# Filler taps rearranged and a sum of squares moved to GpSimd in a two-layer gated DeltaNet and Conformer trunk

### Which function is being tuned?

```python
def hybrid_mixer(h, ...):
    proj = h @ w_in
    ...
    qkv = silu(causal_depthwise_conv(qkv, qkv_conv_w))          # 4 taps
    ...
    o = gated_delta_chunked(q, k, v, g, beta)                    # 8 heads, WY form, a scan over chunks
    o = rmsnorm(o, head_norm) * silu(g_out)
    y_a = o @ w_a_out
    val, gt = split(glu)
    c = val * sigmoid(gt)
    c = causal_depthwise_conv(c, dw_conv_w) + dw_conv_b          # 31 taps
    c = silu(rmsnorm(c, conv_norm))                              # mean of squares over all channels
    y_b = c @ w_b_out
    merged = sigmoid(gate_a) * y_a + sigmoid(gate_b) * y_b
    return merged @ w_o
```

### What was edited?

LATE falls from 8 to 6: two steps of each head's long convolution are done in the head itself instead of the next one, and the two late taps fewer are those ahead of level 0. At the last level the list of fillers grows by three taps. In the recurrence the filler ahead of VN is left out for chunks 1 and 2 and stays for chunk 3. The seven sums of squares of the gate head go from VectorE to GpSimd, which does them between and behind its issues of weight transfers, and VectorE's places for them hold taps or nothing.

```diff
-LATE = 8
+LATE = 6
...
                     end = CONV - LATE if dense else CONV
-                    tap, late, summed = [0], [CONV - LATE], [1]
+                    tap, late = [0], [CONV - LATE]
...
-                    def c_sum():
-
-                        m = summed[0]
-                        summed[0] += 1
-                        dve.wait_ge(cf_done, l * 8 + (m + 1))
-                        if m > 1:
-                            dve.wait_ge(csq_done, l * 7 + (m - 1))
-                        tt(csum[:, :], csum[:, :], csq[m % 2][:, :], ALU.add).then_inc(csq_done, 1)
...
                     behind = [("l", "a", "l", "c"), ("oF", "t", "ohi", "t", "olo", "t"), ((0, 0), "t", (0, 1), "t", (0, 2)),
                               ("t", "t", "t", "t", "t"), ((1, 0), "t", (1, 1), "t", (1, 2)),
-                              ("t", "t", (2, 0), "t", (2, 1), "t", (2, 2))]
+                              ("t", "t", "t", "t", (2, 0), "t", (2, 1), "t", (2, 2), "t")]
...
                         put(behind[lv])
-                        if not dense and lv == 4:
-                            c_sum()
...
-                    for _ in range(LATE - 4):
+                    if dn:
+                        late_tap()
                         late_tap()
                     for lv in range(LEVELS):
                         level(lv)
...
                                 pe_(f"p{c}")
                                 stt(out=R[:, :], ...)
-                                put("t" if dense or c == 1 else "s")
+                                fill(c == 3)
                             pe_(f"vn{c}")
                             ts(VN[:, :], ...)
                             put(("tt", "gt", "tt", "")[c])
                             if c < NC - 1:
                                 pe_(f"os{c}")
                                 ...
-                                put("t" if dense else "s")
+                                fill()
                         fill(CONV)
-                        if not dense:
-                            c_sum()
...   (GpSimd)
+                def c_sum(m):
+
+                    pool.wait_ge(cf_done, l * 8 + (m + 1))
+                    if m > 1:
+                        pool.wait_ge(csq_done, l * 7 + (m - 1))
+                    tt(csum[:, :], csum[:, :], csq[m % 2][:, :], ALU.add).then_inc(csq_done, 1)
+
-                def head(Rd, G, c0, rn, before=True):
+                def head(Rd, G, c0, rn, before=True, gates=False):
...
                         lo(Rd, G, c0 + t + 4)
+                        if gates:
+                            for m in ((1,), (2, 3), (4, 5), (6,))[t]:
+                                c_sum(m)
...
-                head(Rt, Gh + 12, 0, l * 8 + 7)
+                head(Rt, Gh + 12, 0, l * 8 + 7, gates=True)
+                c_sum(KT - 1)
                 square_sum(l * 8 + 7)
```

More of the change, by code:

```diff
@@ L1433, in put @@
                                 late_tap()
-                            elif x == "s":
-                                c_sum()
                             elif x == "c":
```

### What does the profiler show before the change?

One profiled execution on the slowest core, in us unless ns is written; L12 is line 12 of the kernel. 1 busy time (PEld: TensorE's weight loads), 2 busy tenths in 40 slices (PEclk: granted clock), 3 DMA queues, 4 the chain that ended last, 5 costly groups with the idle time before them and its releaser, 6 DMA issues.

```text
span 2780.7 us, 35971 instructions
## 1 busy us (share of the span) xinstructions
PE 2720.4 (98%) x13088; PEld 2264.8 (81%) x13088; DVE 1600.8 (58%) x2503; ACT 1129.8 (41%) x1866; POOL 288.9 (10%) x254
## 2 busy tenths in 40 slices
PE   7999999999999999999999999999999999999999
PEld 6888877878887888888888888787888878888887
DVE  5554357878885355554345543678788843455532
ACT  3322337666663233332222222566566532332221
POOL 1000011212111020000000000211122200100000
PEclk9999999999999999999999999999999999999999
DMA  4333336756654333333333333567666553233332
GB/s 143 104 93 96 97 84 146 110 120 142 122 129 99 94 88 98 98 99 92 99 99 92 97 98 87 114 119 114 124 126 129 122 95 94 77 112 98 92 99 67
DMA packets 478045, 292.53 MB, mean 105 GB/s; under 512 B 12053, under 2 KB 462741, under 8 KB 477941
## 3 DMA queue, kind: packets, MB, share of 16 engines
q1 hardware_dynamic: 462964, 236.63, 33.8%
q0 software_dynamic: 14976, 54.53, 10.3%
HBM read 234.51 MB, written 2.10 MB: 85 GB/s over the span
## 4 chain that ended last, share of the span: by engine, by line
PE 89%; DVE 4%; DMA 3%; ACT 2%; issue 1%; POOL 0%; SPq 0%; DVEq 0%; POOLq 0%; ACTq 0%
PE bank L439 87%; DMA raw<-in_w_in 2%; DMA w_lo<-raw 1%; PE bank L631 1%; PE bank L579 1%; ACT w_hi L808 0%; DVE w_lo L1131 0%; DMA prow<-in_qkv_conv_w 0%; DVE mg_lo L1617 0%; PE bank L667 0%; ACT w_lo L814 0%; DVE qa L1265 0%; DVE g_lo L1147 0%; DVE NT L1489 0%; DVE hf L1563 0%
## 5 line engine op out<-in xcount | busy, mean ns | idle before, releaser
L808 ACT ACTIVATE w_hi<-raw 128x1024 fp32r<-128x1024 f32 x448 | 471.1, 1054 | 643.2 <-PE bank L439 620.3
L1131 DVE TENSOR_TENSOR w_lo<-raw,w_hi 128x1024 fp32r<-128x1024 f32 x344 | 423.2, 1231 | 513.8 <-ACT w_hi L808 513.8
L439 PE MATMUL bank<-h_hi,w_hi 128*128 128x512 f32 x1504 | 589.4, 392 | 12.2 <-DVE sqb L1272 6.2
L439 PE MATMUL bank<-h_lo,w_hi 128*128 128x512 f32 x1504 | 587.0, 390 | 0.0
L439 PE MATMUL bank<-h_hi,w_lo 128*128 128x512 f32 x1504 | 586.9, 390 | 0.0
L439 PE MATMUL bank<-g_hi,w_hi 128*128 128x512 f32 x928 | 384.0, 414 | 8.6 <-DMA w_lo<-raw 6.2
L439 PE MATMUL bank<-g_hi,w_lo 128*128 128x512 f32 x928 | 379.5, 409 | 0.0
L439 PE MATMUL bank<-g_lo,w_hi 128*128 128x512 f32 x928 | 370.7, 399 | 0.0
L439 PEld LDWEIGHTS bank<-h_hi,w_hi 128*128 128x128 f32 x1504 | 283.4, 188 | 73.5 <-issue 8.0
L439 PEld LDWEIGHTS bank<-h_hi,w_lo 128*128 128x128 f32 x1504 | 283.3, 188 | 59.3
L439 PEld LDWEIGHTS bank<-h_lo,w_hi 128*128 128x128 f32 x1504 | 283.5, 188 | 58.5
(11 more groups left out here) (253 smaller groups left out, 3450.9 us busy)
## 6 DMA issues: line engine op xcount, KB each, us to landing
raw<-in_w_in SPq DMA_DIRECT2D x128, 512.0 KB, 8.4
w_lo<-raw POOLq DMA_DIRECT2D x104, 512.0 KB, 5.7
raw<-in_ffn_w_gate SPq DMA_DIRECT2D x88, 512.0 KB, 3.8
raw<-in_ffn_w_up SPq DMA_DIRECT2D x88, 512.0 KB, 3.8
raw<-in_ffn_w_down SPq DMA_DIRECT2D x64, 512.0 KB, 4.0
raw<-in_ffn_w_down SPq DMA_DIRECT2D x32, 384.0 KB, 3.4
raw<-in_w_a_out SPq DMA_DIRECT2D x16, 512.0 KB, 3.9
raw<-in_w_b_out SPq DMA_DIRECT2D x16, 512.0 KB, 4.0
```

The source lines that it names most:

```text
L439: return nc.tensor.matmul(o, a, b, start=start, stop=stop, **kw)
L808: nc.scalar.activation(w_hi[c % SLOTS][:, :], raw[c % SLOTS][:, :], ACT.Copy).then_inc(hi_done, 1)
L1131: tt(w_lo[c % SLOTS][:, :], raw[c % SLOTS][:, :], w_hi[c % SLOTS][:, :].bitcast(F32), ALU.subtract).then_inc(lo_v, 1)
```

### What were the times without the change?

| | us |
|---|---|
| median of 3 runs | 2782.51 |
| runs | 2782.36 to 2785.32 |
| profiled execution, its time | 2782.51 |
| profiled execution, its span | 2780.7 |
| TensorE matmul busy | 2720.4 (98%) |
| TensorE weight load busy | 2264.8 (81%) |
| VectorE busy | 1600.8 (58%) |
| ScalarE busy | 1129.8 (41%) |
| GpSimd busy | 288.9 (10%) |

### Did it help?

The kernel now needs 1.2% more time.

| | before | after |
|---|---|---|
| median, us | 2782.44 | 2818.19 |
| runs, us | 2780.65 to 2785.32 | 2813.31 to 2824.18 |
| profiled execution: time / span, us | 2782.51 / 2780.7 | 2813.21 / 2811.4 |
| TensorE matmul busy, us | 2720.4 | 2727.9 |
| VectorE busy, us | 1600.8 | 1606.3 |

Here both kernels have four runs, so the median before differs a little from that of the three runs above. The kernel became slower: the ratio is 1.012, 95% interval 1.0103 to 1.0138, that is 29 to 38 us. Forecast were 2804 us, 2790 to 2814.

The account below looks back on a forecast made before the run. TensorE was taken to bound the time where the change acts, so only its new or removed waits count: 2782.5 + 26 - 2.4 - 2, about 2804 us, range 2790 to 2814.

Parts of the forecast that it names:

- the step that held: Ahead of the first VN in each head: three added taps, 1.98 us, make TensorE wait 1.64 us; 16 heads, 26 us.
- The forecast's other way: TensorE has unseen other work between VN and its use, hiding the taps; only the gate's 2.4 us goes: 2780 us.
- 0.15 us counted as slack: Between VN's end and TensorE's weight load: 0.15 us of slack, beside VectorE's 0.19 us idle ahead of VN.
- a tap ahead of each later VN: In the recurrence: one tap taken away ahead of each later VN, where TensorE was not waiting, so no gain.
- The step that failed: Gate heads: same three added steps as elsewhere; sums of squares on GpSimd free ScalarE, removing 2.4 us of TensorE's waits.
- The gate's wait: TensorE's waits in two places for a gate that ScalarE made late: 2.4 us, taken as removed.
- Waits for XT and the weights: TensorE's waits for XT (10.2 us) and weights by DMA (6.2 us): shrink by 2 us, as longer heads give transfers time.

### Why the prediction named the right direction and too small a time

**The main cause, and the step that held.** The kernel is slower above all because three more taps (steps of the long convolution on VectorE) stand ahead of the first VN, the step of the recurrence that TensorE loads next as weights. The forecast said that they would overrun VectorE's slack of 0.34 us and stop TensorE for 1.64 us in each head. Ordinary heads grew from 49.03 to 50.67 us, 1.64 us, in 14 heads: 23.0 us of the slowdown. With the rearranged taps alone the kernel took 2802.62 us against 2781.87 us. With the smaller LATE alone, where the two extra taps fall into empty places at the end of the recurrence, it took 2784.33 us, within what can be measured. So the cost is the place of the taps and not their number: they were taken from stretches where TensorE wasn't waiting and put into the one with almost no slack. The forecast's other way, that TensorE has other work to hide the taps, is out: it waited for VN in all 16 heads. That the figure fits to a hundredth is in part luck. Of the 0.15 us counted as slack between VN's end and its load, 0.05 us remained in the trace after (725.66 to 725.71 us), which would have made 1.69 us. The forecast also took away a tap ahead of each later VN, while chunk 3 keeps its own; that changes nothing in the sum.

**The step that failed.** The forecast gave the two gate heads (the last head of each layer, beside which TensorE works on the gates) the same 1.64 us, and saw in the move of the sums of squares to GpSimd only a gain, the 2.4 us by which ScalarE had been late with a gate. That GpSimd's additions could slow VectorE was put at nothing. The gate heads grew by 8.24 and 8.57 us, measured from VectorE's copy into XT, ahead of the head's six levels, to its first reading of the statistics behind the head: 16.8 us in place of 3.3 - 2.4 = 0.9 us. The cause is GpSimd's additions, which hold VectorE up: ten taps took 13.04 us beside five sums, and 6.71 us with the taps rearranged in the same way and the sums left on VectorE: 6.33 / 5 = 1.27 us for each sum. That is as long as a whole sum takes by itself (1.28 us). With the sums alone moved, the kernel took 2791.19 us instead of 2781.87 us, although the wait for the gate was gone. With the additions cut to an eighth of their columns in the changed kernel, the ten taps fell back to 6.9 us and the time to 2799.38 us. Its gate heads were 0.50 and 0.49 us longer than before the change, 1.0 us together, close to the 0.9 us of the forecast. So the additions were what the forecast lacked there: 15.8 of the 16.8 us.

The Trainium skill, "SBUF — State Buffer", section "Who interferes with whom", says that a VectorE instruction with two inputs in SBUF contends with a GpSimd instruction that reads SBUF. Its section "Summary: rules for kernel authors" says that the one that comes second blocks until the first is done. The tap reads `c_raw` and `cacc`, both in SBUF; the trace agrees, with 1.27 us lost by VectorE for each sum.

**What the long wait cost on top.** The ten taps hold up VN and so TensorE for 7.5 us in a gate head, and behind that wait TensorE started again at a granted clock of 0.50, the lower of its two levels (1.2 GHz). From the first matmul with VN to that with the next R took 4.24 us in the first layer and 4.59 us in the second. With the small additions, where the wait was 1.4 us and the clock 1.00, the same matmuls took 2.91 us. That is 1.33 and 1.68 us lost to the clock, 3.0 of the 16.8 us, and it accounts for the 0.33 us by which the second gate head grew more than the first. For this too the costs of the two moves can't just be added: in a gate head the taps alone cost 1.55 us and the sums alone 4.65 us, together 6.2 us; with both it is 8.24 us in the first layer. Ten taps in a row ahead of the first VN also meet five sums; with the sums alone moved, two sums fell beside the seven taps ahead of it.

**The gate's wait.** TensorE's waits for a late gate, 2.4 us in all, vanished as forecast, but they lay in the gate heads, which still grew.

**Waits for XT and the weights.** TensorE's waits for XT (VectorE's copy ahead of a head's levels) and for weights by DMA were forecast to shrink by 2 us, as heads that take longer give transfers more time. In the profiled executions they fell from 16.4 to 9.5 us, 6.9 us. The direction fits: they came to 10.0 us with the rearranged taps alone and 12.7 us with the small additions, where heads take longer too, and to 15.1 us with the smaller LATE alone and 16.8 us with the sums alone moved. These are single executions, and the runs of one kernel spread over 8 to 17 us, so that the size of this term stays open.

**The sum.** For the ordinary heads, the gate heads and these waits, 14 x 1.64 + 16.8 - 6.9 = 32.9 us, against 30.7 us between the two profiled executions; 2 us remain without a name. Put with the gate heads as measured, the forecast's own sum would have been 2782.5 + 23.0 + 16.8 - 2 = 2820 us.

**What the trace before had to say.** Right behind the gate head's statistics an addition of GpSimd lay beside a subtraction of VectorE with two inputs in SBUF. In the timeline of the kernel before:

```profile
834.69 1.30 POOL L1734 TENSOR_TENSOR attn<-attn,NT 128x512 f32<-128x512 f32 x1 [5.23 <-ACT attn L1062]
...
835.42 1.65 DVE L1131 TENSOR_TENSOR w_lo<-raw,w_hi 128x1024 fp32r<-128x1024 f32 x1
...
837.23 1.22 DVE L1131 TENSOR_TENSOR w_lo<-raw,w_hi 128x1024 fp32r<-128x1024 f32 x1
```

The first subtraction overlaps GpSimd's addition by 0.57 us and takes 1.65 us; the second, of the same size, takes 1.22 us. That is a loss of 0.43 us, most of the overlap, and a hint that an addition on GpSimd isn't free for VectorE.

### What carries over to other kernels?

Slack belongs to a place and not to an engine: VectorE was 13% idle in each head, yet had only 0.34 us at the one step that TensorE waits for next, so count the fillers between two steps of the chain against the time between them. Before work goes from VectorE to an idle GpSimd, look at what VectorE runs at that moment: here each addition of 1.28 us, made beside VectorE's two-input steps, took 1.27 us from them and freed only the 0.68 us that VectorE had needed for it. A long wait of TensorE can cost more than its own length, so read the granted clock behind it. When a cost is read off an ordinary pass of a loop, look at the odd pass by itself.

### What did the runs show of the hardware?

Beside GpSimd's additions of 128x512 VectorE's taps lost 1.27 us for each, as long as an addition takes by itself (1.28 us), and the additions lengthened as well, to 1.54 to 1.60 us. Beside additions of 128x64 the ten taps took 6.9 us, 0.2 us more than without any. GpSimd's issue of weight transfers (0.86 us each) showed no such effect: in the ordinary heads it lies beside taps of 0.74 us. Behind a wait of 7.5 us TensorE's granted clock was 0.50; behind waits of 1.1 to 1.4 us in the same place it was 1.00.
